# Attention of a two-layer hybrid backbone: the next query tile's scores ahead of the present tile's turns, and the second map's turns between two slots of filler

## The edit

In TensorE's loop the scores of tile g + 1 are issued ahead of the turns of tile g. In grouped heads the order is then first map's turns, filler slot, second map's turns, filler slot, weighing; before, both maps' turns (with the scores between them), slot, weighing, slot. ScalarE and VectorE follow: in ScalarE's loop the second map's high parts come behind the exponentials and the first slot, and in VectorE's the first maximum stands ahead of the first map's low parts, and the second map's low parts behind the first slot and the scaling of the next tile's probabilities. In differential heads the slots keep their places. The filler of grouped heads in layer 1 is dealt out anew over the same 8 slots, 16 chunks in both.

```diff
--- before.py
+++ after.py
@@ -48,7 +48,7 @@
     (0, "gate"): [8, 4, 4, 8, 4, 4, 8, 4, 4, 8, 4, 4],
     (1, "gate"): [4, 4, 4, 4, 4, 4, 4, 4],
     (0, "gqa"): [3, 3, 2, 3, 3, 2, 3, 3, 2, 3, 2, 3],
-    (1, "gqa"): [4, 4, 2, 2, 1, 1, 1, 1],
+    (1, "gqa"): [3, 3, 2, 2, 2, 2, 1, 1],
     (0, "diff"): [8, 4, 4, 8, 4, 4, 8, 4, 4, 8, 4, 4],
     (1, "diff"): [8, 8, 8, 4, 4, 8, 4, 4],
 }
@@ -773,12 +773,13 @@
                     if i == 0:
                         chunks = project(j + 1)
                     after = items[g + 1] if g + 1 < len(items) else None
-                    turn_probs((l, g, 0), 2 * (g % 2), k0)
                     if after:
                         scores(l, g + 1, after[0], after[2], after[3])
+                    turn_probs((l, g, 0), 2 * (g % 2), k0)
+                    slot(j, 2 * i)
                     if j < 4:
                         turn_probs((l, g, 1), 2 * (g % 2) + 1, k0)
-                    slot(j, 2 * i)
+                        slot(j, 2 * i + 1)
                     if g and items[g - 1][0] >= 4 and items[g - 1][1] % 2:
                         sub_sums((l, g - 1, "ss"), at[l, g - 1, "o"])
                     if i == 0:
@@ -787,7 +788,8 @@
                         weigh((l, g, "o"), j, k0, [at[(l, g, m), p] for m in range(2) for p in range(parts(k0))])
                     elif i % 2:
                         weigh((l, g, "o"), j, k0, [at[(l, e, 0), p] for e in (g - 1, g) for p in range(parts(k0))])
-                    slot(j, 2 * i + 1)
+                    if j >= 4:
+                        slot(j, 2 * i + 1)
                 sub_sums((l, g, "ss"), at[l, g, "o"])
                 at["attention", l] = dict(c.n)
 
@@ -1108,13 +1110,13 @@
                 for g, (j, i, q, k0) in enumerate(items):
                     after = items[g + 1] if g + 1 < len(items) else None
                     turned_hi((l, g, 0), 0 if j < 4 else P * (i % 2), k0)
-                    if j < 4:
-                        turned_hi((l, g, 1), P, k0)
                     if after:
                         exp(0, g + 1, after[3])
                         exp(1, g + 1, after[3])
                     slot(j + 1, 2 * i)
                     if j < 4:
+                        turned_hi((l, g, 1), P, k0)
+                        slot(j + 1, 2 * i + 1)
                         b = take(at[l, g, "o"])
                         for m in range(2):
                             rows = slice(m * HEAD, m * HEAD + HEAD)
@@ -1126,7 +1128,8 @@
                         fn(OSQ, acc[b][:, 0:256], ACT.Square, sem=f"acc_free{b}")
                     if g and items[g - 1][0] >= 4 and items[g - 1][1] % 2:
                         sub_factor(l, g - 1)
-                    slot(j + 1, 2 * i + 1)
+                    if j >= 4:
+                        slot(j + 1, 2 * i + 1)
                     if l and j == 3:
                         conv_bias(l, i)
                     if j == HEADS - 1:
@@ -1599,18 +1602,21 @@
                 gqa_probs(0, 0)
                 for g, (j, i, q, k0) in enumerate(items):
                     after = items[g + 1] if g + 1 < len(items) else None
+                    if after:
+                        maximum(0, g + 1, after[3])
                     turned_lo((l, g, 0), 0 if j < 4 else P * (i % 2), k0)
                     if after:
-                        maximum(0, g + 1, after[3])
+                        maximum(1, g + 1, after[3])
                     if j < 4:
-                        turned_lo((l, g, 1), P, k0)
-                    if after:
-                        maximum(1, g + 1, after[3])
+                        slot(j + 1, 2 * i)
                     if after and after[0] < 4:
                         gqa_probs(g + 1, after[3])
                     elif after:
                         diff_probs(l, g + 1, after[3])
-                    slot(j + 1, 2 * i)
+                    if j < 4:
+                        turned_lo((l, g, 1), P, k0)
+                    else:
+                        slot(j + 1, 2 * i)
                     if g and items[g - 1][0] >= 4 and items[g - 1][1] % 2:
                         sub_norm(l, g - 1, items[g - 1][0], items[g - 1][2])
                     front, behind = HEAD_TAPS[l][j][i] if j in HEAD_TAPS[l] else (0, 0)
```

## What the kernel has to compute

```python
def gqa_attend(q, k, v):
    s = jnp.einsum('bqkgd,btkd->bkgqt', q * ATTN_SCALE, k).astype(jnp.float32)
    p = jax.nn.softmax(s, axis=-1).astype(v.dtype)
    return jnp.einsum('bkgqt,btkd->bqkgd', p, v)

def diff_attend(q, k, v, lam):
    s = jnp.einsum('bqhmd,bthmd->bhmqt', q * ATTN_SCALE, k).astype(jnp.float32)
    p = jax.nn.softmax(s, axis=-1)
    w = (p[:, :, 0] - lam * p[:, :, 1]).astype(v.dtype)
    return jnp.einsum('bhqt,bthe->bqhe', w, v)
...
        if not last:
            oc_gqa = gqa_attend(gqc, gkc, gvc)
            oc_diff = diff_attend(dqc, dkc, dvc, lam)
```

## Baseline

| | before |
|---|---|
| median of 3 runs | 2601.3 us |
| lowest, highest | 2597.71, 2603.03 us |
| the profiled execution's own time | 2599.92 us |
| its span | 2598.1 us |
| mean granted TensorE clock | 0.982 |
| TensorE busy | 2427.8 us (93%) |
| TensorE weight loads | 2179.1 us (84%) |
| VectorE busy | 1204.0 us (46%) |
| ScalarE busy | 1123.5 us (43%) |
| GpSimd busy | 993.2 us (38%) |

### Its profile

One profiled execution on the slowest core, in us unless ns is written; L12 is line 12 of the kernel. 1 busy time (PEld: TensorE's weight loads), 2 busy tenths in 40 slices (PEclk: granted clock), 3 DMA queues, 4 the chain that ended last, 5 costly groups with the idle time before them and its releaser, 6 DMA issues.

```text
span 2598.1 us, 34301 instructions
## 1 busy us (share of the span) xinstructions
PE 2427.8 (93%) x13556; PEld 2179.1 (84%) x13556; DVE 1204.0 (46%) x1882; ACT 1123.5 (43%) x2226; POOL 993.2 (38%) x771
## 2 busy tenths in 40 slices
PE   7999999979998898999999998888999999899998
PEld 3888888869997798999999997777777877788887
DVE  4566666678973223111111114675888973311111
ACT  5565666643244325322331335566665353422221
POOL 2201121257456533543553543211223655444443
PEclk9999999999999999999999999999999999999999
DMA  6100111123234412332332332101111324233332
GB/s 239 33 25 25 33 41 34 37 84 106 62 102 118 158 61 70 114 90 83 113 106 64 114 92 83 45 25 41 49 41 41 106 82 138 81 98 97 97 98 89
DMA packets 62078, 209.02 MB, mean 80 GB/s; under 512 B 7392, under 2 KB 7648, under 8 KB 61664
## 3 DMA queue, kind: packets, MB, share of 16 engines
q1 hardware_dynamic: 61920, 206.84, 26.2%
HBM read 202.62 MB, written 4.19 MB: 80 GB/s over the span
## 4 chain that ended last, share of the span: by engine, by line
PE 47%; DVE 9%; ACT 4%; issue 2%; POOL 0%; DVEq 0%; ACTq 0%
PE acc L546 14%; PE acc L547 14%; PE acc L548 14%; DVE X L1566 3%; ACT M L948 2%; DVE M L1443 2%; PE sco L665 1%; DVE RB L1443 1%; ACT WHI L944 1%; PE aux L546 1%; PE aux L547 1%; PE aux L548 1%; DVE NM L1486 1%; PE aux L728 1%; ACT RB L948 0%
## 5 line engine op out<-in xcount | busy, mean ns | idle before, releaser
L469 POOL TENSOR_TENSOR WLO<-STG,WHI 128x512 fp32r<-128x512 f32 (+2 forms) x760 | 989.2, 1327 | 1581.6 <-ACT WHI L944 1581.0
L546 PE MATMUL acc<-H,WHI 128*128 128x384 f32 (+2 forms) x2016 | 728.1, 361 | 33.9 <-DVE H L1443 21.3
L547 PE MATMUL acc<-H,WHI 128*128 128x384 f32 (+2 forms) x2016 | 710.2, 352 | 0.0
L548 PE MATMUL acc<-H,WLO 128*128 128x384 f32 (+2 forms) x2016 | 710.1, 352 | 0.0
L944 ACT ACTIVATE WHI<-STG 128x512 fp32r<-128x512 f32 (+2 forms) x760 | 409.6, 591 | 567.3 <-PE acc L548 416.4
L546 PEld LDWEIGHTS acc<-H,WHI 128*128 128x128 f32 x2016 | 382.6, 190 | 72.6 <-issue 23.5
L548 PEld LDWEIGHTS acc<-H,WLO 128*128 128x128 f32 x2016 | 382.0, 189 | 25.8
L547 PEld LDWEIGHTS acc<-H,WHI 128*128 128x128 f32 x2016 | 382.9, 190 | 24.3
L546 PE MATMUL acc<-RB,WHI 128*128 128x384 f32 (+1 forms) x816 | 290.0, 355 | 7.9 <-issue 7.6
L1566 DVE SCALAR_TENSOR_TENSOR X<-U,WDW,X 128x783 f32<-128x783 f32 (+1 forms) x248 | 291.4, 1224 | 5.5 <-ACT X L948 3.8
L548 PE MATMUL acc<-RB,WLO 128*128 128x384 f32 (+1 forms) x816 | 288.2, 353 | 0.0
(11 more groups left out here) (128 smaller groups left out, 2910.2 us busy)
## 6 DMA issues: line engine op xcount, KB each, us to landing
STG<-in_w_fi SPq DMA_DIRECT2D x88, 512.0 KB, 3.6
STG<-in_w_mod SPq DMA_DIRECT2D x80, 512.0 KB, 3.6
STG<-in_w_in SPq DMA_DIRECT2D x52, 512.0 KB, 3.6
STG<-in_w_gate SPq DMA_DIRECT2D x48, 512.0 KB, 3.6
STG<-in_w_fo SPq DMA_DIRECT2D x32, 512.0 KB, 3.5
STG<-in_w_br SPq DMA_DIRECT2D x48, 256.0 KB, 2.6
FIRST<-in_w_mod SPq DMA_DIRECT2D x8, 1024.0 KB, 19.6
STG<-in_w_out SPq DMA_DIRECT2D x16, 512.0 KB, 3.7
```

The costliest lines, as they stand in the source:

```text
L469: nc.gpsimd.tensor_tensor(WLO[:, s, a:a + w], STG[:, g, a:a + w], WHI[:, s, a:a + w].bitcast(F32), ALU.subtract).then_inc(S("w_split"), 1)
L546: nc.tensor.matmul(dst, lh, rh, start=first, stop=False)
L547: nc.tensor.matmul(dst, lh, rl, start=False, stop=False)
L548: return nc.tensor.matmul(dst, ll, rh, start=False, stop=last)
```

## Timing with the edit

New time over old: 1.0085, so slower.

The changed kernel took 2622.18 us (median of 4 runs, 2618.88 to 2626.92), beside 2601.99 us for the kernel before: ratio 1.0085, 95% interval 1.0064 to 1.0105. It is slower by 0.9%, some 20 us.

The account below looks back on a forecast made before the run. The prediction took TensorE as busiest, waiting mostly at turns, with the wait moving to the weighing in grouped heads' longer loop. Terms +22 - 5 - 8 = +9 us gave 2610 us, range 2592 to 2625.

Parts of the forecast that it names:

- The waits attacked: TensorE's turns in both layers' attention: filler hides 27.0 us of bank waits, earlier scores attack 11.2 us of probability waits.
- The loop: Grouped heads, small filler: second subtraction behind the scaling makes a latent tile at least 9.3 us, where it took 7.66 us.
- the mean loss at 0.9 us: Latent tiles of grouped heads with small filler, 12 per layer: estimated mean loss 0.9 us, about +22 us, saved bank waits included.
- The scores' own place: Scores placed ahead of a turn give the next probabilities 1.3 us more, counted as a gain.
- The last grouped head: Grouped head with the differential heads' filler: gains about 5 us of bank waits.
- The differential heads: Attention of both layers: they gain perhaps 8 of the 11.2 us waited for finished probabilities.
- The way to the other side: Second subtraction early enough in most tiles, bank waits and much of 11.2 us go, time near 2575 us; faster 0.19.

## Review

### Why the prediction was right in its direction, and its size was half

**The main cause.** In grouped heads the weighing needs the low parts of both maps. The change put the second map's subtraction behind the next tile's maxima, exponentials, first slot and scaling, so that scores, maximum, subtraction, maximum, exponential, scaling, second subtraction, weighing and the next scores became one loop with no filler in it that is long enough to cover it. A latent tile of layer 0 that took 7.66 us from scores to scores took 9.6 us, and in both attentions together TensorE waited 43.9 us at the weighing where it had waited 7.2 us. Behind some of these waits its clock fell to half, and that made a good part of the loss (an estimate of some 15 us, worked out below). With the grouped heads left in the old order and only the differential heads changed the kernel took 2585.5 us, 0.5% under the kernel before; the whole change took 2622.2 us, 0.9% over it. The grouped heads alone make that difference. With the second subtraction moved in front of the scaling, and nothing else, the kernel took 2608.1 us, 0.4% over the kernel before: about half of the loss goes with this one place.

**The waits attacked are gone.** The prediction took the wait for a free bank at the turn (27.0 us) and the wait for a differential head's probabilities (11.2 us) as removed. They fell to 1.7 and 0.6 us. Right.

**The loop.** It put the shortest loop at 9.3 us, from 4.8 us between the end of the scores and the end of the scaling, 1.02 us of subtraction, 2.2 us of weighing and 1.32 us of scores. The latent tile of layer 0 without an evacuation ahead of its second high part took 9.6 us. Right to 0.3 us. For one of these terms the Trainium skill has a price too: "VectorE: DVE Perf Modes", section on the TRN2 errata, gives VectorE 120 + N cycles at 0.96 GHz from PSUM, an estimate of 0.525 us for one subtraction of 384 columns. The trace has 0.51 us for one (1.02 us for two), so it agrees within 3%.

**Where the size failed: terms left out.** The prediction put the mean loss at 0.9 us in 24 latent tiles, +22 us. Grouped heads 1 to 3 lost 18.7 us in layer 0 and 18.0 us in layer 1, +36.7 us. Two terms were missing. One is the clock of TensorE: in these heads it cost about 11 us more than before (an estimate, see the clock below). The other is layer 0's tiles of context queries: of the 18.7 us 6.4 lie in them, for the second subtraction stands behind the scaling there as well, and the 12 latent tiles lost 12.1 us, 1.0 us each. Taking the clock's part off leaves about 25 us, some 4 of them in context tiles, near the +22 us of the sum. So the mean of 0.9 us, which was an estimate, is about what the order costs at full clock, and what made 22 into 36.7 us is mostly the clock.

**A step inside that mean: ScalarE.** The prediction named only VectorE's order. The second map's high part stands behind ScalarE's first slot as well, and there lie evacuations of projections and, in layer 1, the split of a weight tile. In layer 0 the tile with two evacuations in that slot took 10.2 us, the next one, without, 9.6 us, and moving VectorE's subtraction in front of the scaling left the first at 10.2 us. In layer 1 it is this, ScalarE, VectorE and TensorE after the change:

```profile
1697.43 0.77 ACT L950 ACTIVATE M<-acc,EC,V 128x512 f32<-128x512 f32 x1
...
1698.57 1.15 ACT L946 ACTIVATE WHI<-STG 128x512 fp32r<-128x512 f32 x2
...
1699.61 0.88 ACT L950 ACTIVATE RB<-aux 128x384 fp32r<-128x384 f32 x2
1700.14 1.02 DVE L1446 TENSOR_TENSOR RB<-aux,RB 128x384 fp32r<-128x384 f32 x2 [1.75 <-ACT RB L950]
1700.84 2.05 PE L693 MATMUL aux<-M,K 128*128 128x256 f32 x4 [3.03 <-DVE RB L1446]
```

The high part, which could have been copied once the exponential was done at 1697.43, starts 2.2 us later; VectorE, which had finished the scaling, waits 1.75 us, and TensorE 3.03 us for a bank. That the table of filler was dealt out anew kept the loss smaller: with the table of before the changed kernel took 2632.2 us.

**The scores' own place.** The prediction counted scores ahead of the turns as a gain. In differential heads it is one. In grouped heads it isn't: with the scores ahead everywhere but both turns together, the kernel took 2605.2 us against 2585.5 us, since the scores had covered the subtraction that frees the first bank, and the first maximum now stands in front of it (waits for a bank 36.3 us). Once the turns are split it matters little: with the scores of grouped heads left behind the first turn the kernel took 2616.3 us.

**The last grouped head** was to gain 5 us; it gained 2.0 us in layer 0 and lost 4.3 us in layer 1, nearly all of it by the clock (an estimate of 3.9 us). **The differential heads** were to gain 8 us; they gained 14.4 us in layer 0 and lost 2.1 us in layer 1, 12.3 us together. All else was 6.1 us shorter. So +36.7 + 2.3 - 12.3 - 6.1 = +20.6 us of span, where the forecast was +9. The time, 2622.2 us, lay within the range of 2592 to 2625 us, near its upper end. That it lay within it was in part luck: the differential heads gained more than was forecast, and the 6.1 us of stages that the change doesn't touch are variation, against a margin of 2.8 us. The way to the other side, that the second subtraction comes early enough in most tiles, did not hold in any grouped head with small filler.

**The clock, a part that the prediction put at nothing.** TensorE's busy time rose by 15.2 us for the same 13556 matmuls, and the granted clock fell from 0.99 to 0.94 over layer 1's attention. It fell to 1.2 GHz behind waits that had grown, as here after the change, behind a wait of 2.64 us; the second row gives the busy times from 1679.80 to 1682.50 us, at a granted clock of 0.50:

```profile
1678.87 0.36 PE L546 MATMUL acc<-RB 128*128 128x256 f32 x1 [2.64 <-DVE RB L1446]
...
1679.80:1682.50 2.70, 2.70 (x14) 2.53 (x12) 0.00 (x0) 0.00 (x0) 1.40 (x2) 0.50 0.23 26
```

The Trainium skill, "TensorE: Matmul & The Clock Gate", section "HAM oscillation — how this bites in real kernels", tells of the same pattern for waits on a DMA: such waits between bursts of matmuls bring the array back to the lower clock. In this trace the waits are for VectorE, and the clock falls behind them too. Not each wait did it: behind one of 2.35 us at 226 us the clock stayed at 1.00.

What the lower clock costs is read from tiles of the changed kernel that do the same work at either clock: first the third latent tile of a head of layer 0, in the first head and in the third, then the second tile of a head of layer 1, in the second head and in the third.

```profile
118.36:130.01 11.65, 9.74 (x58) 8.90 (x58) 5.25 (x10) 6.03 (x14) 2.51 (x2) 0.81 0.02 2
228.76:238.38 9.62, 7.74 (x59) 7.00 (x59) 5.25 (x10) 6.04 (x14) 2.05 (x2) 1.00 0.00 0
1692.27:1706.66 14.39, 11.36 (x59) 9.63 (x59) 7.99 (x15) 7.82 (x17) 2.50 (x2) 0.76 0.11 37
1737.22:1748.99 11.77, 8.74 (x59) 7.32 (x58) 7.99 (x15) 7.83 (x17) 2.50 (x2) 1.00 0.11 25
```

TensorE was busy 2.0 and 2.6 us longer, and the tiles took 2.0 and 2.6 us longer. The slow matmuls were those of the weighing, in layer 1 those of the head sums too, behind the wait and inside the loop, so that nothing hid them. Where no tile of the kernel itself ran at full clock, the kernel with 12 matmuls laid into the waits has one; here the last tile of a head of layer 1, after the change and then with the added matmuls:

```profile
1670.74:1682.56 11.82, 8.94 (x51) 7.30 (x50) 5.25 (x10) 5.58 (x13) 2.52 (x2) 0.79 0.06 6
1678.65:1688.17 9.52, 8.19 (x62) 6.94 (x62) 5.25 (x10) 5.57 (x13) 2.41 (x2) 1.00 0.01 2
```

Summed over such pairs the lower clock cost about 17 us in the grouped heads of the changed kernel (13 us of it in heads 1 to 3) and about 2 us in those of the kernel before. This is an estimate, but the difference agrees with the 15.2 us of busy time. Executions of one kernel show the same: those of the kernel before with a mean granted clock of 0.983 took 2594.6 to 2595.7 us, those with 0.978 took 2604.0 to 2606.1 us. The kernel with the added matmuls was no faster as a whole, 2626.7 us: all grouped heads together took 3.3 us less (405.5 against 408.8 us), for the added work cost most of what the clock gave back. So the two parts of the loss are the longer loop, and the clock that fell behind the waits in it; no run separates them fully.

### What to carry to other kernels

Before work is moved into a wait, follow the loop between the engines and ask what the moved instruction now stands behind on every engine, in program order: the wait at the turn went, and a longer one at the next consumer of both results took its place. The same move paid in layer 0's differential heads, where TensorE had enough other work, and lost in grouped heads, where the loop was the limit, so that it is better made by kind of stage than everywhere. Count the side work in front of the result too, on every engine: here 2.2 us of ScalarE's stood there in some tiles. Count every kind of tile that goes through the loop, here the context tiles as well. And ask which work of the busiest engine follows the new wait inside the loop, as it may run at the lower clock.

### What the runs showed of the hardware

TensorE's clock reacts to short waits: behind waits of 2 to 3 us it was granted at half for stretches of 3 to 7 us in the changed kernel, above all in layer 1's grouped heads (0.91 in the mean). A rise of 15 us in TensorE's busy time was here a real part of the loss: where the slow matmuls stood behind the wait and ahead of the next scores, the tile grew by as much as they did (2.6 us of busy time and 2.6 us of tile in layer 1). Matmuls laid into the waits brought the clock back (0.94 to 0.98, 0.91 to 0.95), at a price of about what they gained.
